# Attention: every transpose split into two of 64 rows

## What was changed

Each 128x128 transpose becomes two: rows 0 to 63 and rows 64 to 127 of the probabilities, each 64 rows by 128 columns as weights with a 64x64 piece of the identity moving, in the array's two row halves. The upper and the lower halves go to different PSUM banks (`turned[1]` and `turned[0]`). A third bank, `beside`, takes both halves of the fifth key tile of each head and of the output transposes; its lower halves are done first (beside the upper halves of the near blocks), its upper halves last. The output transposes of step - 4 move into the same run of pairs, so the separate `turn_out` is left only for the last two steps. One wait at the top now stands for the whole run. ScalarE copies the lower halves of all near blocks, VectorE the upper ones and the fifth tiles; the number of elements copied stays.

```diff
-                        for z, (j, x, y) in enumerate(part):
-                            at = columns(s, j, tiles(s, j) * P).start + y * P
-                            last = pe.transpose(turned[b][:, z * P:(z + 1) * P], probs(s, x, slice(at, at + P)),
-                                                ident[:, :])
-                        last.then_inc(s_t[b], 1)
+                def turn_beside(s, z, h):
+
+                    if z < 2 and fifth(s):
+                        at = columns(s, 0, tiles(s, 0) * P).start + 4 * P
+                        return pe.transpose(beside[:, z * P + h * HD:z * P + (h + 1) * HD],
+                                            probs(s, z, slice(at, at + P))[half(h), :], ident[half(h), half(h)])
+                    j = z - 2 * fifth(s)
+                    return pe.transpose(o_turned[:, j * P + h * HD:j * P + (h + 1) * HD],
+                                        o_sb[half(h), (s - 2) % 2, j * P:(j + 1) * P], ident[half(h), half(h)])
+
+                def turn_near(s, z, h):
+
+                    x, at = block_at(s, z)
+                    return pe.transpose(turned[h][:, z * HD:(z + 1) * HD], probs(s, x, at)[half(h), :],
+                                        ident[half(h), half(h)])
...
+                    n, m = 2 * near(s), besides(s)
+                    pe.wait_ge(s_exp, 2 * units(s + 1))
+                    for h in range(2):
+                        after(pe, s_copied[h], s)
+                    after(pe, s_fifth, fifths(s))
+                    after(pe, s_out, s - 2)
+                    after(pe, s_o_sb, s - 1)
+                    for z in range(n + m):
+                        if z == n:
+                            pe.wait_ge(s_lower, sum(besides(i) > 0 for i in range(s + 1)))
+                        upper = turn_near(s, z, 1) if z < n else turn_beside(s, z - n, 1)
+                        if z == n - 1:
+                            upper.then_inc(s_upper, 1)
+                        lower = turn_beside(s, z, 0) if z < m else turn_near(s, z - m, 0)
+                        if z == m - 1:
+                            lower.then_inc(s_lower, 1)
+                    lower.then_inc(s_t, 1)
...
-                    if step >= 4:
+                    if step >= NS + 2:
                         turn_out(step - 4)
```

More of the change, by code:

```diff
@@ L1240, in quarter, with near, fifth, fifths @@
         return J * N_BLK + tokens[0] // BT
[L1242 to L1257, removed]
+    def near(s):
+        return sum(tiles(s, j) for j in range(2)) if is_a(s) else min(tiles(s, 0), 4)
+    def fifth(s):
+        return not is_a(s) and tiles(s, 0) > 4
+    def fifths(s):
+        return sum(fifth(i) for i in range(min(max(s, 0), NS)))
+    def besides(s):
+        return 2 * fifth(s) + (len(STEPS[s - 2][1]) if s >= 2 else 0)
+    def block_at(s, z):
+        x, y = divmod(z, near(s))
+        j, y = divmod(y + A_WIN - tiles(s, 0), A_WIN) if is_a(s) else (0, y)
+        base = j * A_FULL + y * P if is_a(s) else columns(s, 0, tiles(s, 0) * P).start + y * P
+        return x, slice(base, base + P)
+    def first_block(s):
+        return (A_WIN - tiles(s, 0)) * P if is_a(s) else 0
     LOADS = 4
@@ L1289, in stage_attention @@
         sum_s = [room.bank(f"sum_s{x}", 2) for x in range(2)]
-        turned = [room.bank(f"turned{j}") for j in range(3)]
+        turned = [room.bank(f"turned{j}") for j in range(2)]
+        beside = room.bank("beside")
         sum_o = room.bank("sum_o")
-        o_turned = turned[2][:, 2 * P:4 * P]
+        o_turned = beside[:, 2 * P:4 * P]
         s_ident = room.sem("s_ident")
@@ L1304, in stage_attention @@
         s_sink_exp = room.sem("s_sink_exp")
-        s_t = [room.sem(f"s_turned{j}") for j in range(3)]
-        s_copied = [room.sem(f"s_copied{j}") for j in range(3)]
+        s_upper = room.sem("s_turned_upper")
+        s_t = room.sem("s_turned")
+        s_lower = room.sem("s_turned_beside_lower")
+        s_copied = [room.sem(f"s_copied{j}") for j in range(2)]
+        s_fifth = room.sem("s_copied_fifth")
         s_o = room.sem("s_o")
         s_o_sb = room.sem("s_o_copied")
-        s_ot = room.sem("s_o_turned")
         s_whole = room.sem("s_whole")
@@ L1321, in probs, with half, copy_near, copy_fifth @@
             return (probs_a if is_a(s) else probs_b)[:, s % 2, x, at]
-        def copy(engine, instruction, s, j, part):
+        def half(h):
+            return slice(h * HD, (h + 1) * HD)
+        def copy_near(engine, instruction, s, h):
             after(engine, s_o, 2 * units(s - 1) if s >= 1 else 0)
[L1326 to L1334, removed]
+            engine.wait_ge((s_t, s_upper)[h], s + 1)
+            n, at = near(s), first_block(s)
+            to = turned_sb[:, s % 2, :, at:at + n * P].rearrange("p x (y c) -> p x y c", c=P)
+            instruction(to[:, :, :, half(h)],
+                        turned[h][:, 0:2 * n * HD].rearrange("p (x y c) -> p x y c", x=2, c=HD)).then_inc(s_copied[h], 1)
+        def copy_fifth(engine, instruction, s):
+            engine.wait_ge(s_t, s + 1)
+            instruction(turned_sb[:, s % 2, :, 4 * P:5 * P],
+                        beside[:, 0:2 * P].rearrange("p (x c) -> p x c", x=2)).then_inc(s_fifth, 1)
         def stored(engine):
@@ L1453, in exp @@
                     act.wait_ge(s_max, 2 * (units(s) + j) + x + 1)
-                    for b in range(3):
-                        after(act, s_t[b], fillings(s - 1, b))
+                    after(act, s_t, s - 1)
                     if s in (A0, A0 + 1):
@@ L1470, in copy_o @@
                 def copy_o(s):
-                    after(act, s_ot, s - 1)
+                    after(act, s_t, s + 1 if s >= 2 else 0)
                     act.wait_ge(s_o, 2 * units(s + 1))
@@ L1496, in _ @@
                         if 2 <= step < NS + 2 and lane == 0:
-                            copy(act, copied, step - 2, *pieces(step - 2)[0])
+                            copy_near(act, copied, step - 2, 0)
                     for J in range(2 * N_PAIR - 1):
@@ L1553, in divide @@
                     dve.reciprocal(share[:, s % 4, 0:n], denominator).then_inc(s_den, 1)
-                    dve.wait_ge(s_ot, s + 1)
+                    dve.wait_ge(s_t, s + 3)
                     if tokens[0] == 0 and J >= 2:
@@ L1564, in _ @@
                     if 2 <= step < NS + 2:
-                        for j, part in pieces(step - 2)[1:]:
-                            copy(dve, dve.tensor_copy, step - 2, j, part)
+                        copy_near(dve, dve.tensor_copy, step - 2, 1)
+                        if fifth(step - 2):
+                            copy_fifth(dve, dve.tensor_copy, step - 2)
                     if step >= 4:
@@ L1605, in turn @@
                         pe.wait_ge(s_ident, 2)
[L1606 to L1611, removed]
-                        for z, (j, x, y) in enumerate(part):
-                            at = columns(s, j, tiles(s, j) * P).start + y * P
-                            last = pe.transpose(turned[b][:, z * P:(z + 1) * P], probs(s, x, slice(at, at + P)),
-                                                ident[:, :])
-                        last.then_inc(s_t[b], 1)
+                    n, m = 2 * near(s), besides(s)
[15 more added lines that the diff above has]
+                    lower.then_inc(s_t, 1)
                 def values(s):
                     J, tokens = STEPS[s]
-                    for b in range(3):
-                        after(pe, s_copied[b], fillings(s + 1, b))
+                    for h in range(2):
+                        pe.wait_ge(s_copied[h], s + 1)
+                    after(pe, s_fifth, fifths(s + 1))
                     after(pe, s_o_sb, s)
@@ L1630, in values @@
                             v_at = v_t[(J * N_BLK + tile // BT) % V_RING]
-                            at = j * A_FULL + y * P
+                            at = (j * A_FULL + (A_WIN - w) * P if is_a(s) else 0) + y * P
                             for x in range(2):
@@ L1642, in turn_out @@
                     after(pe, s_out, s)
-                    after(pe, s_copied[2], fillings(s + 2, 2))
                     for j in range(len(STEPS[s][1])):
@@ L1646, in turn_out @@
                                             ident[:, :])
-                    last.then_inc(s_ot, 1)
+                    last.then_inc(s_t, 1)
                 for step in range(NS + 4):
```

## The program it belongs to

```python
sc = jnp.einsum('bnchd,bnlhd->bnhcl', qc, kb).astype(jnp.float32) * (HEAD_DIM ** -0.5) + bias
p = jax.nn.softmax(sc, axis=-1)
o = jnp.einsum('bnhcl,bnlhd->bnchd', p.astype(v.dtype), vb)
```

## Where the time went without the edit

| | |
|---|---|
| median of 3 runs | 2725.51 us (2724.83 to 2726.12) |
| span of the profiled execution | 2722.2 us |
| TensorE busy, whole span | 2680.2 us (98%) |
| first and last probability transposes of group B start | 523.9 and 737.7 us |
| first and last probability transposes of group A start | 740.2 and 835.4 us |
| 523 to 737 us: TensorE, VectorE, ScalarE busy | 211.95, 165.97, 142.40 us of 214 |
| 740 to 840 us: TensorE, VectorE, ScalarE busy | 98.75, 79.58, 84.69 us of 100 |
| granted TensorE clock in these two stretches | 0.98, 1.00 of full speed |

### Its profile

How to read it: one execution, slowest core, us unless ns; L and a number is a source line. 1 busy time by engine, 2 the same in 40 slices (tenths; PEclk the granted TensorE clock), 3 DMA queues, 4 the chain that set the end, 5 groups by cost and what they waited for, 6 DMA issues and landing times.

```text
span 2722.2 us, 40351 instructions
## 1 busy us (share of the span) xinstructions
PE 2680.2 (98%) x14690; PEld 2235.1 (82%) x14690; DVE 1553.8 (57%) x2413; ACT 1042.0 (38%) x2069; POOL 1004.7 (37%) x778
## 2 busy tenths in 40 slices
PE   9999999999999999999999999999999999999998
PEld 9888888788888887888887888888888888788877
DVE  3266664677784332333337766668766666654365
ACT  6434333366784223333234333334333332222342
POOL 7745444311011113121125555455555543430031
PEclk9999999999999999999999999999999999999999
DMA  8868878544495342223235333335333326644454
GB/s 281 280 198 297 280 230 276 184 141 143 127 248 194 136 152 111 63 77 93 82 127 175 107 99 116 101 105 193 116 115 103 99 92 221 227 147 146 141 177 144
DMA packets 263722, 431.69 MB, mean 159 GB/s; under 512 B 18800, under 2 KB 158064, under 8 KB 262512
## 3 DMA queue, kind: packets, MB, share of 16 engines
q1 hardware_dynamic: 226112, 361.58, 40.7%
q10 hardware_dynamic: 37424, 67.65, 7.7%
HBM read 288.65 MB, written 135.27 MB: 156 GB/s over the span
## 4 chain that ended last, share of the span: by engine, by line
PE 56%; DVE 2%; DMA 1%; ACT 1%; SPq 1%; issue 1%; POOL 0%; POOLq 0%; ACTq 0%; DVEq 0%
PE gu_acc L51 10%; PE gu_acc L52 10%; PE gu_acc L53 10%; PE down_acc L51 4%; PE down_acc L53 4%; PE down_acc L52 4%; PE cross_sum_o L51 2%; PE cross_sum_s L51 2%; PE cross_sum_o L53 2%; PE cross_sum_s L53 2%; PE cross_sum_s L52 2%; PE cross_sum_o L52 2%; DMA beside_turned<-a_d 1%; DVE gu_t L2639 1%; PE cross_turned L2314 0%
## 5 line engine op out<-in xcount | busy, mean ns | idle before, releaser
L51 PE MATMUL gu_acc<-gu_t,shared_m 128*128 128x512 f32 x704 | 274.3, 390 | 3.2 <-DVE gu_t L2639 3.1
L53 PE MATMUL gu_acc<-gu_t,shared_m 128*128 128x512 f32 x704 | 273.9, 389 | 0.0
L52 PE MATMUL gu_acc<-gu_t,shared_m 128*128 128x512 f32 x704 | 273.9, 389 | 0.0
L430 POOL TENSOR_TENSOR front_wq_lo<-front_wq_raw,front_wq_hi 128x1024 fp32r<-128x1024 f32 x72 | 177.0, 2460 | 199.4 <-ACT front_wq_hi L426 199.2
L2582 ACT ACTIVATE shared_m<-kept_x 128x512 fp32r<-128x512 f32 x175 | 109.1, 628 | 213.6 <-PE gu_acc L53 179.7
L51 PEld LDWEIGHTS gu_acc<-gu_t,shared_m 128*128 128x128 f32 x704 | 132.1, 188 | 32.3 <-issue 3.7
L53 PEld LDWEIGHTS gu_acc<-gu_t,shared_m 128*128 128x128 f32 x704 | 132.1, 188 | 27.4
L52 PEld LDWEIGHTS gu_acc<-gu_t,shared_m 128*128 128x128 f32 x704 | 132.1, 188 | 27.3
L426 ACT ACTIVATE front_wq_hi<-front_wq_raw 128x1024 fp32r<-128x1024 f32 x72 | 76.1, 1057 | 187.1 <-PE qkv_acc L53 176.5
L51 PE MATMUL gu_acc<-shared_m 128*128 128x512 f32 x352 | 137.1, 390 | 0.4 <-DVE shared_m L1909 0.4
L53 PE MATMUL gu_acc<-shared_m 128*128 128x512 f32 x352 | 137.0, 389 | 0.0
(11 more groups left out here) (353 smaller groups left out, 7458.1 us busy)
## 6 DMA issues: line engine op xcount, KB each, us to landing
front_wq_raw<-in_w_in ACTq DMA_DIRECT2D x69, 512.0 KB, 4.3
head_h<-qk_d SPq DMA_DIRECT2D x48, 512.0 KB, 5.4
ahead_w_even<-in_w_gate SPq DMA_DIRECT2D x44, 512.0 KB, 4.5
kept_x<-in_w_up SPq DMA_DIRECT2D x44, 512.0 KB, 4.4
a_d<-gu_a_mix SPq DMA_DIRECT2D x88, 256.0 KB, 3.2
a_d<-gu_a SPq DMA_DIRECT2D x66, 256.0 KB, 4.2
kept_x<-in_w_down SPq DMA_DIRECT2D x56, 256.0 KB, 4.7
shared_m<-a_d SPq DMA_DIRECT2D x19, 704.0 KB, 4.3
```

The lines of the kernel that those rows point to most:

```text
L51: pe.matmul(out, l_hi, r_hi, start=first, stop=False)
L52: pe.matmul(out, l_hi, r_lo, start=False, stop=False)
L53: return pe.matmul(out, l_lo, r_hi, start=False, stop=last)
L430: pool.tensor_tensor(self.lo[:, i % Q_SLOTS, :], self.raw[:, i % Q_RAW, :], raw(self.hi[:, i % Q_SLOTS, :]), ALU.subtract).then_inc(self.s ...
```

## A guess before measuring

TensorE was taken to bound attention's 96 steps. Longer stalls less the saved shape switch gave +33 us, with about 7 us from the pairs +40 us: 2765 us, range 2735 to 2790.

## Timing with the edit

The edit hardly moved the run time (+0.45%).

The changed kernel takes 2738.94 us (median of 4 runs, 2737.24 to 2740.32) against 2725.82 us before: ratio 1.0045, 95% interval 1.0034 to 1.0057, so it is 13.1 us slower. The forecast was 2765 us, 39 us slower, with a range from 2735 to 2790 us.

The account below looks back on a forecast made before the run.

Parts of the forecast that it names:

- the sign: Whole kernel: slower, chance 0.82; faster 0.14, within 0.2% 0.04.
- The wait: Head of attention's transpose batch: TensorE stalls for ScalarE's output copy, about 0.48 us more per B step, 0.59 per A step.
- the price of a pair: Attention's transposes: two half transposes, set by their loads, cost about 0.11 to 0.12 us, so no gain.
- the sum: Attention on TensorE's path: +33 us net of stalls and shape switch, with about 7 us from pairs: +40 us.
- a loss of 7: Attention's transposes: halving them loses about 7 us, within 0 to 12 us over 624 + 312 pairs.
- The reading of the scores: Attention's score products: set by their loads, 0.12 us per pair, although a pair streams only 192 columns.
- The forecast's rival: Attention's transposes: half loads fully side by side, 0.054 us per pair, 50 us back against 33, about 2709 us; faster 0.14.
- The switch: Between attention's transposes and scores: sharing a shape gives back 0.17 us per step.
- VectorE would stay under the longer step: Attention steps: VectorE's chain of copies, division and maxima stays shorter than the longer step; no size given.

## Review

### Why the prediction was right on the sign and wrong on the size

**Main cause, shown.** The change puts the transposes of the outputs at the head of the batch, so in every step TensorE waits for ScalarE to copy the output of the value products that TensorE has just done. With this order alone, and all transposes left at 128 rows, the kernel took 2776.5 us against 2724.4, 52.1 us more. With the changed kernel's halves and order kept, but the output taken one round later, so that its copy had long ended, it took 2696.4 us: 42.6 us less than the changed kernel's 2738.9. The wait costs more than the halves give, and that is why the change is slower. The forecast named this wait, with the right direction.

**The step that failed: the price of a pair.** A pair is two half transposes, one in each row half of the array, in the place of one whole transpose. The prediction took a pair at 0.11 to 0.12 us, no better than the 0.107 us of a whole transpose, since the score products in that same 64-row shape come at 0.12 us a pair while they stream only 192 columns. In the trace after, eleven pairs take 0.68 us, 0.062 us each. Over the 932 pairs that is 932 x 0.045 = 42 us of TensorE's time given back, where the sum had a loss of 7. The reading of the scores was right: in a run of such products alone, float32r pairs stayed at about 0.108 us from 64 to 192 columns. What failed was to carry that floor from float32r products, the type of the scores, to float32 transposes. Measured by themselves, float32 transposes took 0.11 us whole and 0.10 us with half the weight columns but the same 128 moving ones, 0.063 us as a half with 64 moving, and 0.067 us as a pair of such halves. So the two row halves run side by side, and the number of loaded columns is not the price. The moving columns, which the change halves, are most likely what sets it; the halves also have half the rows, which no run varied by itself. The forecast's rival had this step nearly right, with full overlap at 0.054 us a pair; its 2709 us came out too low because it kept the forecast's wait.

The Trainium skill, "TensorE: Matmul & The Clock Gate", section "LDWEIGHTS (loading the stationary operand)", has a load take the number of its columns over 1.2 in ns, whatever the number of rows. That makes an estimated 0.107 us for 128 columns, for a pair too if its two loads run side by side, and twice that if they follow one another. The float32r products agree with it (0.108 us a pair). The float32 transposes do not (0.062 us for two loads of 128 columns, and 0.063 us for each single one in one row half alone), and the measurement decides.

**The halves alone are a gain.** With halved transposes and the old order the kernel took 2707.1 us against 2726.5, 19.4 us less: a full group-B step fell from 3.66 to 3.35 us, a group-A step from 3.11 to 2.88. So both parts were real and of opposite sign: +52.1 us for the order, -19.4 us for the halves, +32.7 us by addition. The change measured +13.1. The 19.6 us between come from what the two parts do only together; no run tests this by itself, and the following is an estimate from the steps in the traces. The gaps at changes of shape between the first transpose and the scores are 0.17 us per round before and with the order alone, about 0.30 us with the halves alone, and none in the changed kernel, which is so 0.30 us a round below the addition: 28 us over 94 rounds. The output transposes in pairs give 124 x 0.045 = 6 us more. Against this, the waits are longer than with the order alone (0.77 for 0.70 and 0.99 for 0.81 us, some 10 us), and the score products take 0.04 us longer per step (4 us).

**The wait was foreseen, and undersized.** The prediction had TensorE's wait for ScalarE's copy at 0.48 us more per group-B step and 0.59 per group-A step, 50 us in all, from the end of that copy in the trace before. The loads' idle time ahead of the transposes rose from 0.17 to 0.77 and 0.99 us, so by 0.60 and 0.82 us, about 65 us in all. In group B the measure missed the hand-over from ScalarE back to TensorE: with the order alone, 0.70 us of idle stood there, 0.53 more than before. In group A something new came up: the copy of the output stands in ScalarE's queue behind three exponentials, and those behind the copy of the transposes, which waits for TensorE. The two engines wait for each other in turn, 3.35 us per round. The prediction checked that VectorE would stay under the longer step and did not check ScalarE.

**The sign was partly luck.** With a pair at its measured price and the forecast's own wait, the sum would have been 33 us lost less 42 us gained: about 2717 us, faster and below the range. The two errors pull in opposite directions, the pairs by 49 us and the wait by 15, and so the measured 2738.9 us is still slower and just inside the range from 2735 to 2790.

**The switch was foreseen.** The prediction gave back the 0.17 us between transposes and scores, which now have the same shape; they are gone in the trace after. The Trainium skill says the same in "TensorEngine Tiling (Array Packing)", section "Key Properties": a change of tiling mode drains the engine; this case's traces agree, with loads idle for 0.10 to 0.19 us at each change of shape (0.17 ahead of the scores) and not at all between transposes and scores once their shape is the same.

**The sum, redone with measured terms.** Wait +0.60 x 64 + 0.82 x 32 = 65 us, switch -0.17 x 96 = -16 us, pairs -42 us: +7 us. The stretch from the first load of the scores to the first of the value products is 0.04 us longer (1.11 us for 1.07 in group B), for a reason that stays open: +4 us. After, beside the start of the scores at 719.00, then before, beside 720.01:

```profile
720.11 0.85 PEld L1675 LDWEIGHTS att_sum_o<-att_turned_sb,head_h 128*64 128x64 f32 x16 [0.19 <-ACT att_turned_sb L1486]
...
721.08 0.63 PEld L1633 LDWEIGHTS att_sum_o<-att_turned_sb,head_h 128*64 128x64 f32 x12 [0.19 <-issue]
```

About 6 us more come from two places outside the regular steps, which makes 17 us by this estimate, against 14.5 measured for the stage and 13.1 for the kernel. The granted clock stays at 1.2 GHz for 13.7 us at the start of the stage, against 6.8 before; of the 14.5 us more in the stage 2.6 fall in this first quarter of group B; that the clock is their cause is not tested. And near its end two stores are issued from ScalarE's queue, where the copy of the output stands behind them, and now TensorE behind the copy (timeline after):

```profile
834.61 3.00 ACTq L1505 DMA_DIRECT2D mix_d<-att_out  x1
...
837.71 0.38 ACT L1492 ACTIVATE att_o_sb<-att_sum_o 128x256 f32<-128x256 f32 x1 [1.98 <-issue]
...
838.24 0.24 PE L1634 MATMUL att_turned<-wout_ident,att_probs_a 64*128 64x64 f32 x1 [2.88 <-ACT att_o_sb L1492]
```

Right behind this idle time the granted clock is halved for 3.4 us. The stretches after, 838.80 to 842.30, then 835.40 to 838.20 us (us, busy and count of PE, PEld, DVE, ACT, POOL, granted clock, DMA share, GB/s):

```profile
838.80:842.30 3.50, 3.50 (x37) 3.13 (x33) 2.55 (x11) 2.00 (x8) 0.35 (x2) 0.52 0.38 101
835.40:838.20 2.80, 0.00 (x0) 0.00 (x0) 0.84 (x6) 0.82 (x5) 0.35 (x2) 1.00 0.98 286
```

These two steps took 5.43 and 4.81 us instead of 3.35 each, 3.5 us in all; before, the pause at the stores made one step of 3.67 us instead of 3.11. That the idle time brought the lower clock is not tested by itself: in the stretches the one follows the other.

### What to carry to other kernels

When operations are merged into one batch, look up what each of them waits for and what stands just ahead in its producer's queue: a wait that hid behind the batch is paid in full at its head, here 0.53 to 0.82 us more in a full step, over 96 steps, and taking the same operand one round later turned 13 us lost into 28 us gained. A floor read off one kind of product (float32r, 0.108 us) is not the price of another in the same shape: look for rows of the same type, or count both cases as likely.

### What was not expected of the hardware

- A pair of float32 half transposes, 64 rows by 128 columns with 64 moving columns, took 0.062 us, while a pair of float32r products with the same shape of weights had a floor of 0.108 us. The loads' recorded lengths differ too, 0.139 and 0.188 us. Why the float32r floor is there stays open.
- Half transposes in one row half alone took 0.063 us each, and in both row halves 0.067 us per pair: the second half was nearly free.
- The same store near the end held its queue for 3.00 us after the change (the row of 834.61 above) and 1.91 us before (the row below), for a reason that stays open.

```profile
824.34 1.91 ACTq L1487 DMA_DIRECT2D mix_d<-att_out  x1
```
